# One time-reversed S5 chunk scan on GpSimd in place of two scans on VectorE and GpSimd

## What was changed

Both directions go into one buffer S, laid out direction, group, real/imaginary, sequence, step. For direction 1 ScalarE writes the chunk sums with time reversed, in three copies instead of one. One scan on GpSimd then covers both directions: four operations a step, each on 64 x 224 elements, where the real/imaginary crossing is an access with a negative step and the signs sit in copied factors (A8R, A8I, PRJ, PIJ and others, copied once a block by GpSimd). The carry, the combination with it (in two halves of 16 steps) and the writing of Xp (reversed back for direction 1) follow on GpSimd too; VectorE does no scan. M, E, F and F2 get two buffers each, used in turn, and the scratch T shares memory with t1, t2, Ft, F2t, Qt and Pt. The order in which the loop issues its parts stays as it was. Three small inputs are laid out anew on the host. In the diff the equivalent carry code is left out.

```diff
-        T = [A.f32([128, 16, NK]) for _ in range(5)]
-        TI = A.f32([128, 16, NK]).bitcast(I32)
...
-        Mb = A.bf16([128, 2, G8, 128]); Eb = A.bf16([128, 2, G8, 128]); Fb = A.bf16([128, 2, G8, 128]); F2b = A.bf16([128, 2, G8, 128])
-        r_M = Res("M"); r_E = Res("E"); r_F = Res("F")
+        _tv = lambda x: x.rearrange("p g m -> p (g m)")[:, 0:16 * NK].rearrange("p (a k) -> p a k", k=NK)
+        T = [_tv(t1), _tv(t2), _tv(Ft), _tv(F2t), _tv(Qt)]
+        TI = _tv(Pt).bitcast(I32)
+        MbP = [A.bf16([128, 2, G8, 128]) for _ in range(2)]; EbP = [A.bf16([128, 2, G8, 128]) for _ in range(2)]
+        FbP = [A.bf16([128, 2, G8, 128]) for _ in range(2)]; F2bP = [A.bf16([128, 2, G8, 128]) for _ in range(2)]
+        rMP = [Res("M0"), Res("M1")]; rEP = [Res("E0"), Res("E1")]; rFP = [Res("F0"), Res("F1")]
...
-        Sloc = [A.f32([64, 2, G8, 7, 32]) for _ in range(2)]; r_S = [Res("S0"), Res("S1")]
-        stA = [A.f32([64, 2, G8, 7]) for _ in range(2)]; stB = [A.f32([64, 2, G8, 7]) for _ in range(2)]
-        XE = [A.f32([64, 4, 2, G8]) for _ in range(2)]; Xin = [A.f32([64, 2, G8]) for _ in range(2)]
-        ct1 = [A.f32([64, 2, G8]) for _ in range(2)]; ct2 = [A.f32([64, 2, G8]) for _ in range(2)]
-        W1 = [A.f32([64, 2, G8, 32]) for _ in range(2)]; W2 = [A.f32([64, 2, G8, 32]) for _ in range(2)]
-        Xp = A.bf16([64, 2, 2, G8, 96]); r_Xp = [Res("Xp0"), Res("Xp1")]
+        Sflat = A.f32([64, 2 * G8 * 2 * 7 * 32]); r_S = Res("S")
+        S = Sflat.rearrange("p (d g r s j) -> p d g r s j", d=2, g=G8, r=2, s=7)
...
-                    OP(ACT, "copy", [rps], [r_S[d]], out=Sloc[d][:, :, i].rearrange("p r s j -> p r (s j)"),
-                       in_=ps[0:64, 0:448].rearrange("p (r j) -> p r j", r=2))
-
+                    src = ps[0:64, 0:448].rearrange("p (r j) -> p r j", r=2)
+                    dst = S[:, d, i].rearrange("p r s j -> p r (s j)")
+                    if d == 0:
+                        OP(ACT, "copy", [rps], [r_S], out=dst, in_=src)
+                    else:
+                        OP(ACT, "copy", [rps], [r_S], out=dst[:, :, 0:64].rearrange("p r (s j) -> p r s j", s=2)[:, :, :, ::-1],
+                           in_=src[:, :, 0:64].rearrange("p r (s j) -> p r s j", s=2))
+                        OP(ACT, "copy", [rps], [r_S], out=dst[:, :, 64:192][:, :, ::-1], in_=src[:, :, 64:192])
+                        OP(ACT, "copy", [rps], [r_S], out=dst[:, :, 192:224][:, :, ::-1], in_=src[:, :, 192:224])
+
+            E_ = SCE
+            RS = [r_S]
+            WS = [r_S]
+            RTB = [r_S, r_tab]
+            bc14 = lambda x: x.unsqueeze(2).broadcast_to([64, 16, 14])
+            bc2 = lambda x: x.unsqueeze(2).broadcast_to([64, 16, 2])
+            OP(E_, "tensor_copy", RTB, WS, out=A8R, in_=bc14(PR[0:64, :, 25]))
+            OP(E_, "tensor_copy", RTB, WS, out=A8I, in_=bc14(PI[0:64, :, 25]))
+            OP(E_, "tensor_copy", RTB, WS, out=A256R, in_=bc2(PR[0:64, :, 26]))
+            OP(E_, "tensor_copy", RTB, WS, out=A256I, in_=bc2(PI[0:64, :, 26]))
+            OP(E_, "tensor_copy", RTB, WS, out=PRJ, in_=PR[0:64, :, 27:59])
+            OP(E_, "tensor_copy", RTB, WS, out=PIJ, in_=PI[0:64, :, 27:59])
+            a8i4 = A8I.rearrange("p a (r s) -> p a r s", r=2)
+            TS(E_, a8i4[:, :, 1, :], a8i4[:, :, 1, :], -1.0, None, ALU.mult, None, RS, WS)
+            TT(E_, A256I, A256I, SG, ALU.mult, RS, WS)
+            Sj = lambda j: S[:, :, :, :, :, j].rearrange("p d g r s -> p (d g) (r s)")
+            Sj4 = lambda j: S[:, :, :, :, :, j].rearrange("p d g r s -> p (d g) r s")
+            tB4 = tB.rearrange("p a (r s) -> p a r s", r=2)
+            for j in range(1, 32):
+                TT(E_, tA, A8R, Sj(j - 1), ALU.mult, RS, WS)
+                TT(E_, tB, A8I, Sj(j - 1), ALU.mult, RS, WS)
+                TT(E_, Sj(j), Sj(j), tA, ALU.add, RS, WS)
+                TT(E_, Sj4(j), Sj4(j), tB4[:, :, ::-1, :], ALU.add, RS, WS)
...
+            So = S[:, :, :, :, 6, :].rearrange("p d g r j -> p (d g) r j")
+            for jh in range(2):
+                js = slice(jh * 16, (jh + 1) * 16)
+                TT(E_, Wa, PRJ[:, :, js].unsqueeze(2).broadcast_to([64, 16, 2, 16]), Xin.unsqueeze(3).broadcast_to([64, 16, 2, 16]), ALU.mult, RS, WS)
+                TT(E_, Wb, PIJ[:, :, js].unsqueeze(2).broadcast_to([64, 16, 2, 16]), Xis.unsqueeze(3).broadcast_to([64, 16, 2, 16]), ALU.mult, RS, WS)
+                TT(E_, So[:, :, :, js], So[:, :, :, js], Wa, ALU.add, RS, WS)
+                TT(E_, So[:, :, :, js], So[:, :, :, js], Wb[:, :, ::-1, :], ALU.add, RS, WS)
+            RX = [r_S, r_Xp]
+            WX = [r_Xp, r_S]
+            P.op(E_, (lambda e: e.memset(Xp, 0.0)), reads=RX, writes=WX)
...
-                E_ = SE[d]
-                S = Sloc[d]
-                RS = [r_S[d], r_tab, r_c5]
-                WS = [r_S[d]]
-                dsl = slice(d * G8, (d + 1) * G8)
-                a8r = PR[0:64, dsl, 25]; a8i = PI[0:64, dsl, 25]
-                a8rb = a8r.unsqueeze(1).unsqueeze(3).broadcast_to([64, 2, G8, 7])
-                a8ib = a8i.unsqueeze(1).unsqueeze(3).broadcast_to([64, 2, G8, 7])
-                tA, tB = stA[d], stB[d]
-                steps = range(1, 32) if d == 0 else range(30, -1, -1)
-                for j in steps:
-                    jp = j - 1 if d == 0 else j + 1
-                    Xprev = S[:, :, :, :, jp]
-                    Xc = S[:, :, :, :, j]
-                    TT(E_, tA, a8rb, Xprev, ALU.mult, RS, WS)
-                    TT(E_, tB, a8ib, Xprev, ALU.mult, RS, WS)
-                    TT(E_, Xc, Xc, tA, ALU.add, RS, WS)
-                    TT(E_, Xc[:, 0], Xc[:, 0], tB[:, 1], ALU.subtract, RS, WS)
-                    TT(E_, Xc[:, 1], Xc[:, 1], tB[:, 0], ALU.add, RS, WS)
...
+                for r in range(2):
+                    dstp = Xp[:, d, r, :, 0:64].rearrange("p g (s j) -> p g s j", s=2)
+                    if d == 0:
+                        OP(E_, "tensor_copy", RX, WX, out=dstp[:, :, :, 1:32], in_=S[:, 0, :, r, 0:2, 0:31])
+                        OP(E_, "tensor_copy", RX, WX, out=Xp[:, 0, r, :, 65:96], in_=S[:, 0, :, r, 6, 0:31])
+                        OP(E_, "tensor_copy", RX, WX, out=Xp[:, 0, r, :, 64], in_=xin4[:, 0, :, r])
                     else:
+                        OP(E_, "tensor_copy", RX, WX, out=dstp[:, :, :, 0:31], in_=S[:, 1, :, r, 0:2, 30::-1])
+                        OP(E_, "tensor_copy", RX, WX, out=Xp[:, 1, r, :, 64:95], in_=S[:, 1, :, r, 6, 30::-1])
+                        OP(E_, "tensor_copy", RX, WX, out=Xp[:, 1, r, :, 95], in_=xin4[:, 1, :, r])
```

More of the change, by code:

```diff
@@ L316, in build_program @@
     dcol_in = din("dcol_in", [128, 128])
-    h0_in = din("h0_in", [64, 2, 2, 128])
-    oh_in = din("oh_in", [64, 4])
+    h0_in = din("h0_in", [64, 2, 128, 2])
+    oh_in = din("oh_in", [64, 4, 32])
     w_uq = din("w_uq", [1024, 3072])
@@ L741, in build_program @@
         kt_sb = A.f32([128, 2, NK]); sgn = A.f32([128, 1]); maskM = A.f32([128, 2, 128]); dcol = A.f32([128, 128])
-        h0_sb = A.f32([64, 2, 2, 128]); oh_sb = A.f32([64, 4]); FIN = A.f32([64, 2, 2, 2, 128])
+        h0_sb = A.f32([64, 2, 128, 2]); oh_sb = A.f32([64, 4, 32]); FIN = A.f32([64, 2, 2, 2, 128])
         r_c5 = Res("c5"); r_fin = Res("fin")
@@ L760, in build_program @@
         Ug = A.bf16([128, G8, 224]); r_Ug = Res("Ug")
-        Sloc = [A.f32([64, 2, G8, 7, 32]) for _ in range(2)]; r_S = [Res("S0"), Res("S1")]
-        stA = [A.f32([64, 2, G8, 7]) for _ in range(2)]; stB = [A.f32([64, 2, G8, 7]) for _ in range(2)]
-        XE = [A.f32([64, 4, 2, G8]) for _ in range(2)]; Xin = [A.f32([64, 2, G8]) for _ in range(2)]
-        ct1 = [A.f32([64, 2, G8]) for _ in range(2)]; ct2 = [A.f32([64, 2, G8]) for _ in range(2)]
-        W1 = [A.f32([64, 2, G8, 32]) for _ in range(2)]; W2 = [A.f32([64, 2, G8, 32]) for _ in range(2)]
-        Xp = A.bf16([64, 2, 2, G8, 96]); r_Xp = [Res("Xp0"), Res("Xp1")]
+        Sflat = A.f32([64, 2 * G8 * 2 * 7 * 32]); r_S = Res("S")
+        S = Sflat.rearrange("p (d g r s j) -> p d g r s j", d=2, g=G8, r=2, s=7)
+        A8R = A.f32([64, 16, 14]); A8I = A.f32([64, 16, 14]); A256R = A.f32([64, 16, 2]); A256I = A.f32([64, 16, 2])
+        PRJ = A.f32([64, 16, 32]); PIJ = A.f32([64, 16, 32]); SG = A.f32([64, 16, 2])
+        tA = A.f32([64, 16, 14]); tB = A.f32([64, 16, 14])
+        XE = A.f32([64, 4, 16, 2]); Xin = A.f32([64, 16, 2]); Xis = A.f32([64, 16, 2]); c1 = A.f32([64, 16, 2]); c2 = A.f32([64, 16, 2])
+        Wa = A.f32([64, 16, 2, 16]); Wb = A.f32([64, 16, 2, 16])
+        Xp = A.bf16([64, 2, 2, G8, 96]); r_Xp = Res("Xp")
         Ysb = A.f32([128, G8, 96]); r_Ysb = Res()
         YTM = A.f32([96, 8, 128]); r_YTM = Res()
-        SE = [DVE, POOL]
+        SCE = POOL
+        P.op(SCE, (lambda e: e.memset(SG, 1.0)), writes=[r_S])
+        P.op(SCE, (lambda e: e.memset(SG[:, :, 1:2], -1.0)), reads=[r_S], writes=[r_S])
         for gb in range(16):
             g0 = gb * G8
+            par = gb % 2
```

(85 more changed lines are left out.)

## The program it belongs to

```python
def _s5_scan(u, h0, ab_re, ab_im, bb_re, bb_im, c_re, c_im, reverse):
    bu_re = jnp.einsum("blgc,gnc->blgn", u, bb_re)
    bu_im = jnp.einsum("blgc,gnc->blgn", u, bb_im)
    a_re = jnp.broadcast_to(ab_re, bu_re.shape)
    a_im = jnp.broadcast_to(ab_im, bu_im.shape)
    pa_re, pa_im, x_re, x_im = lax.associative_scan(
        _affine_combine, (a_re, a_im, bu_re, bu_im), reverse=reverse, axis=1)
    if h0 is None:
        idx = 0 if reverse else -1
        final = (x_re[:, idx], x_im[:, idx])
    else:
        h_re = h0[0][:, None]
        h_im = h0[1][:, None]
        x_re, x_im = (x_re + pa_re * h_re - pa_im * h_im,
                      x_im + pa_re * h_im + pa_im * h_re)
        final = None
    y = (jnp.einsum("blgn,gcn->blgc", x_re, c_re)
         - jnp.einsum("blgn,gcn->blgc", x_im, c_im))
    return y, final
...
    for d in range(N_DIR):
...
        y_d, fin = _s5_scan(ug, h0_d, ab_re, ab_im, bb_re, bb_im,
                            c_re[d].astype(jnp.float32), c_im[d].astype(jnp.float32), reverse=(d == 1))
        y = y + y_d.reshape(B, L, W)
```

## The kernel as it stood

| | |
|---|---|
| time, median of 2 runs | 9331.08 us (9227.08 and 9435.08) |
| the profiled execution, its time | 9244.15 us |
| its span, slowest core (core 6) | 9242.6 us |
| VectorE busy | 3015.1 us (33%) |
| GpSimd busy | 1594.8 us (17%) |
| ScalarE busy | 1149.0 us (12%) |
| TensorE matmul busy | 4065.6 us (44%) |
| share of the chain that ended last: GpSimd, VectorE, ScalarE | 14%, 14%, 7% |
| one block, from GpSimd's last copy (4265.65 us) to its last in the next (4480.43 us) | 214.8 us |

### One profiled run, no edit

How to read it: one execution, slowest core, us unless ns; L and a number is a source line. 1 busy time by engine, 2 the same in 40 slices (tenths; PEclk the granted TensorE clock), 3 DMA queues, 4 the chain that set the end, 5 groups by cost and what they waited for, 6 DMA issues and landing times.

```text
span 9242.6 us, 86454 instructions; the slowest of 8 cores (9158.7 to 9242.6 us)
## 1 busy us (share of the span) xinstructions
PE 4065.6 (44%) x28515; PEld 2919.0 (32%) x28712; DVE 3015.1 (33%) x6077; ACT 1149.0 (12%) x2099; POOL 1594.8 (17%) x3261
## 2 busy tenths in 40 slices
PE   0022768479999961111111111111114455466790
PEld 0011667448966641110001111100102222233580
DVE  0001110200000016666666665566652222222115
ACT  0000220310000001111111111111111222200001
POOL 1010000000000003333333333333330000000000
PEclk9986879689999985555555555555557655588895
DMA  9999243266378840000000000000013111166882
GB/s 120 122 127 146 41 88 43 73 83 95 55 111 121 121 72 5 5 7 7 5 5 5 5 5 5 5 5 5 5 17 45 17 13 14 20 89 92 84 107 111
DMA packets 793412, 484.33 MB, mean 52 GB/s; under 512 B 65732, under 2 KB 782788, under 8 KB 789380
## 3 DMA queue, kind: packets, MB, share of 16 engines
q0 software_dynamic: 712304, 350.76, 32.8%
q1 hardware_dynamic: 80664, 128.03, 4.6%
HBM read 789.23 MB, written 40.27 MB: 90 GB/s over the span
## 4 chain that ended last, share of the span: by engine, by line
PE 40%; DVE 14%; POOL 14%; DMA 13%; issue 9%; ACT 7%; another core or an unknown queue 2%; POOLq 1%; DVEq 0%; ACTq 0%; SPq 0%
POOL arena L727 14%; DVE arena L727 13%; PE psf L655 13%; PE psf L565 9%; DMA arena<-w_ada 6%; ACT arena L727 4%; PE psf L1234 3%; DMA arena<-w_pb 2%; ACT arena L477 2%; PE psf L1211 2%; PE psf L1206 1%; PE psf L505 1%; PE psf L857 1%; DMA arena<-w_o 1%
## 5 line engine op out<-in xcount | busy, mean ns | idle before, releaser
L727 DVE TENSOR_TENSOR arena<-arena 64x56 f32<-64x56 f32 (+7 forms) x3824 | 1975.3, 517 | 2201.4 <-ACT arena L727 1761.9
L727 POOL TENSOR_TENSOR arena<-arena 64x112 f32<-64x112 f32 (+3 forms) x2848 | 1182.6, 415 | 2219.0 <-ACT arena L727 1298.2
L655 PE MATMUL psf<-arena 128*128 128x256 bf16 (+1 forms) x7057 | 1164.7, 326 | 115.9 <-DVE arena L727 88.5
L655 PEld LDWEIGHTS psf<-arena 128*128 128x128 bf16 x7168 | 702.7, 98 | 577.6 <-issue 117.4
L973 PE MATMUL psf<-arena 64*128 64x64 bf16 (+1 forms) x512 | 111.5, 218 | 1722.7 <-DVE arena L727 1521.0
L565 PE MATMUL psf<-arena 128*64 128x256 bf16 (+1 forms) x6144 | 858.5, 303 | 0.0
L565 PEld LDWEIGHTS psf<-arena 128*64 128x64 bf16 (+1 forms) x6144 | 858.1, 230 | 0.1
L857 PE MATMUL psf<-arena 128*128 128x128 f32 x512 | 114.7, 397 | 1138.8 <-DVE arena L727 1138.8
L973 PEld LDWEIGHTS psf<-arena 64*128 64x128 bf16 x512 | 52.1, 102 | 1752.6 <-issue 1730.1
L379 POOL DMA_DIRECT2D arena<-w_in x79 | 132.5, 1677 | 2411.3 <-PE psf L565 1061.1
L727 DVE TENSOR_TENSOR arena<-psf,arena 128x256 f32<-128x256 f32 (+2 forms) x384 | 184.4, 480 | 1109.1 <-PE psf L1234 345.6
(11 more groups left out here) (139 smaller groups left out, 4256.7 us busy)
## 6 DMA issues: line engine op xcount, KB each, us to landing
arena<-w_in POOLq DMA_DIRECT2D x78, 2048.0 KB, 18.1
arena<-w_ada POOLq DMA_DIRECT2D x48, 2048.0 KB, 45.6
arena<-w_o POOLq DMA_DIRECT2D x16, 2048.0 KB, 37.8
arena<-x_own SPq DMA_DIRECT2D x12, 2048.0 KB, 10.5
arena<-x_aux SPq DMA_DIRECT2D x8, 2048.0 KB, 10.4
arena<-w_pa POOLq DMA_DIRECT2D x16, 1024.0 KB, 19.3
arena<-w_pb POOLq DMA_DIRECT2D x16, 1024.0 KB, 14.2
y_out<-arena SPq DMA_DIRECT2D x6, 2048.0 KB, 7.2
```

The lines of the kernel that those rows point to most:

```text
L655: P.op(PE, (lambda e, ps=ps, wv=wv, kc=kc, c2=c2, n0=n0, n=n: e.matmul(ps[:, 0:n], lhsT=wv[:, kc, c2 * 128:(c2 + 1) * 128], rhs=xT[:, kc, ...
L727: P.op(eng, (lambda e, meth=meth, kw=kw: getattr(e, meth)(**kw)), reads=reads, writes=writes)
```

## Timing with the edit

Slower: a run takes 8.0% more time than it did.

| | before | after |
|---|---|---|
| median of all runs | 9387.82 us (10 runs) | 10079.46 us (12 runs) |
| ratio, with its 95% interval | | 1.0797 (1.0719 to 1.0875): slower |
| profiled execution | 9244.15 us | 9981.95 us |
| its span, slowest core | 9242.6 us | 9980.4 us |
| GpSimd, VectorE busy | 1594.8, 3015.1 us | 2288.3, 1765.4 us |

A forecast was written before the change was run, and what follows sets the result against it. The prediction took each block as a serial loop of about 215 us with GpSimd's scan on the path; its terms made +37 us a block, 590 over 16 blocks, on 9244 us: 9830 us, range 9650 to 10010 us.

The forecast's parts named there:

- VectorE would gain nothing from being freed: S5 loop: VectorE's next tables wait 34.9 us for an Exp behind output copies that wait for the scan; freeing VectorE frees nothing.
- steps: 124 operations on 224 elements for 155 on 112 or 56: GpSimd's merged scan: 124 operations at 0.83 us with the gap take 103 us against 85.2, so +18 us a block.
- copies of the factors: GpSimd, once a block: copying the factors for the merged scan adds 5 us.
- carry and its adding: GpSimd: adding the carry takes eight operations on 512 elements, 10 us against 5; the carry chain stays near 11 us.
- writing Xp: GpSimd: twice the memset and three times as many copies add about 5.5 us a block.
- ScalarE's copies of the chunk sums: ScalarE, direction 1: 24 copies instead of 8 within its 9.55 us row, about +4 us a block.
- the price of a step operation: GpSimd's merged scan: 224 elements cost about 0.69 us, interpolated from 459 ns at 112 and 727 ns at 256.
- The strongest way to the other side: Wide GpSimd operations mostly fixed cost: at 459 ns steps save 11 us; with added copies at half price, about 9350 us.

## Review

### Why the direction was right and the size wrong

**The cause of the outcome.** The S5 loop is a chain, and the scan is a link of it whichever engine runs it. Before, two scans stood side by side in that link. The change put both on GpSimd, one engine, while VectorE stood idle for them. With both scans moved to GpSimd but not merged, the kernel took 10790.6 us, 1547 more than the 9243 of before; merging them gives back 809, and the changed kernel's 9982 remain. With the merged scan on VectorE instead, the time could not be told from that of before (ratio 1.000, 0.9930 to 1.0069), and a block took 218.5 us against 215.0 before and 261.2 after the change. So merging saves half of what the move costs, and GpSimd, the slower of the two engines at this scan (781 against 551 ns for a step operation), pays the rest.

**VectorE would gain nothing from being freed: right.** The prediction said that its next tables wait for an Exp that stands on ScalarE behind output copies, which wait for the scan. After the change VectorE was idle for 185.7 us until that Exp. With the next block's tables issued ahead of this block's outputs, and nothing else changed, GpSimd's wait for its next scan fell from 113.3 to 36.8 us and the kernel went from 9980 to 9258 us: the order was the obstacle. In the old order the second buffers of M, E, F and F2 could not help, since what VectorE waited for was the Exp; no run has the new order without them, so what they are worth there is not shown.

**The terms, in us a block.**

| term | forecast | measured |
|---|---|---|
| steps: 124 operations on 224 elements for 155 on 112 or 56 | +18 | +29.9 (115.1 against 85.2) |
| copies of the factors | +5 | +4.2 |
| carry and its adding | +5 | +2.2 (18.7 against 16.5) |
| writing Xp | +5.5 | +5.1 (9.8 against 4.7) |
| ScalarE's copies of the chunk sums | +4 | +4.1 (13.62 against 9.55) |
| sum | +37 | +45.5; the mean length of a block rose by 46.1 |

**The step that failed** is the price of a step operation, forecast at 0.69 us by interpolation between 459 ns at 112 elements and 727 ns at 256. It took 781 ns. (A straight line between the two points gives 0.67 us, and +15 instead of +18 for the steps, so the method was further off than its figure.) The point at 112 was a step operation, whose elements lie 128 bytes apart; the point at 256 was the adding of the carry, whose elements lie in rows of 32 side by side. With the 224 elements laid side by side the operation took 646 ns. The rows of one kind would have given nearly the right price: the in-place adds of a step took 330 ns at 56 elements and 482 at 112, a rise of 2.71 ns an element, which continued to 224 gives 786 ns; the same add then took 788 ns on average. Over 124 operations the 90 ns between 0.69 and 0.78 us are 11 us, nearly all of the 12 us by which the steps were too small; the other terms together were 4 us too large. GpSimd's step operations were as long alone as beside VectorE's scan (85.00 against 85.22 us for the same steps), so the base point was not at fault. The carry term is where sharing played in: before, GpSimd's carry and its adding took 16.5 us beside VectorE's, but 14.1 us with both unmerged scans on GpSimd and VectorE idle. Of the 4.6 us that the merged form adds to these 14.1, 2.4 come back because VectorE no longer works beside it. The Trainium skill, GPSIMD Engine Reference, section "Performance pitfalls for Q7 kernels", says of kernels written for GpSimd's cores that reads of SBUF with a step of more than 8 bytes cost about half as much again per element. The runs, with built-in operations, agree in direction with a smaller size: whole operations, their fixed part included, are 21% longer (781 against 646 ns).

**The range.** The forecast added its 590 us to the 9244 us of the profiled execution. The median of all runs of before is 9388 us and that of after 10079 us, outside the range of 9650 to 10010; the profiled execution at 9982 us is inside it. Of the miss of 249 us (10079 less 9830), about 148 are the loop (738 less 590). The rest, some 100 us, is no matter of the mechanism: the forecast was put on one profiled execution, and that of after lay 97 us below its median as well. Put on the median of before, the same 590 us would have given 9978 us.

**The strongest way to the other side** was that wide operations on GpSimd are mostly fixed cost, 459 ns whatever the width. From 112 to 224 elements they grew from 457 to 781 ns: most of the cost is per element. The unmerged scans take 310 step operations for as many elements as the 124 merged ones, and 170 us on GpSimd alone (twice 85) against 115. So each operation saved gives back 0.3 us, the 0.14 between two operations included. The 9350 us that the prediction put on this case do not follow from its terms either: 11 us saved in the steps, 5 for the carry and half of the 14.5 us of copies and writing leave about 1 us a block, and some 9265 us.

### What to carry to other kernels

Before moving work from one of two engines that run side by side to the other, find what the freed engine would do next and what it waits for: where an in-order engine holds its next input behind the moved work, the freed time is worth nothing until the order of issue changes. Take the price of a wider operation from rows with the same spacing of elements, not from rows of another access. And when such idle time is filled, don't count on both engines keeping their pace: with VectorE's two-input operations on 1024 elements beside it, a step of GpSimd's scan took 1603 ns instead of 781, and the longer scan took back 28 of the 76 us that had been won.

### What was not expected of the hardware

- Spacing seems to cost on VectorE as well. With its step elements 128 bytes apart an operation on 224 elements took 551 ns, with GpSimd idle, where its in-place adds on rows of 32 took 417 ns for 256 (beside small operations of GpSimd). No run laid the step's elements side by side on VectorE, so this is argued and not shown. The Trainium skill, Vector Engine (DVE) Microarchitecture Reference, section "Measured stream behaviour on trn2", says that a port streams at the full rate only where its elements come in runs of at least two adjacent 4-byte words from an 8-byte boundary on; the two figures are in line with it.
- Who loses when the two engines share differs. In the steps of the kernel before GpSimd lost nothing (85.22 against 85.00 us with VectorE idle), while VectorE did: its operations on 112 elements took 440 ns instead of the 348 before GpSimd began, those on 56 elements 452 instead of 248. Behind the steps GpSimd lost: beside VectorE's operations on 512 elements (684 ns each) its own on 8 and 16 elements took up to 752 ns, against about 200 to 220 with VectorE idle. And beside VectorE's operations on 128x1024 both lost: GpSimd's 224 elements went from 781 to 1603 ns, VectorE's 1024 from 1226 to 1579. The Trainium skill, SBUF — State Buffer, section "Who interferes with whom", says that a two-input VectorE operation and a GpSimd operation that reads SBUF exclude each other and that the order of issue decides who waits. All three are in line with one waiting for the other; why GpSimd never waited in the steps stays open.
- ScalarE writing 448 elements scattered by 896 bytes took 904 ns, against 527 ns with the elements side by side.
